# Top-256 selection from signs made in place, and new orders in the prologue, the products and the FFN

## The edit

Once the threshold is known, ScalarE replaces each score tile by the sign of the scaled score less the threshold, in place, with the sum of the signs beside it. `select` then takes three passes of VectorE and one operation on a column: equality with zero times two, a running sum, and one comparison that writes the mask. Three tiles are done in front of attention, and tiles 5, 6 and 7 behind items 7 to 9, 13 to 15 and 19 to 21. The high and low parts of the mixer's output move from the last block to items 31 to 41, half of the output norm from block 7 to block 6, and GpSimd's two low weight parts two blocks earlier. In the prologue, two of VectorE's weighted sums become matmul rows. Every split product takes `act_hi` by `w_lo` second and `act_lo` by `w_hi` third, and waits for `act_lo` only ahead of that third term. In the down product VectorE accumulates ahead of the next low weight part.

```diff
@@ -71,8 +71,9 @@
 BITS_IN_V = (1, 1, 1, 2, 1, 1, 1, 2)
 BITS_IN_UNIT = {2: 2, 3: 2, 4: 2, 5: 2, 6: 3, 7: 2, 8: 2, 9: 3, 10: 3}
 assert sum(BITS_IN_V) + sum(BITS_IN_UNIT.values()) == BITS
-EARLY_SEL = (SEL0, SEL0 + 1)
-SELECT_FROM = {4: 2, 5: 13, 6: 29, 7: 36}
+EARLY_SEL = (SEL0, SEL0 + 1, SEL0 + 2)
+SELECT_FROM = {5: 7, 6: 13, 7: 19}
+MIX_AT = (31, 33, 37, 39)
 
 
 def column(i):
...
@@ -484,7 +485,7 @@
 
         ADA_EARLY = 2
         SCALE_ROWS, SCALE_SUMS = (0, 2, 4, 6), (1, 3, 5, 7)
-        SHIFT_ROWS, SHIFT_SUMS, SHIFT_COLS = (0, 2, 4), (1, 3, 5, 6), (7,)
+        SHIFT_ROWS, SHIFT_SUMS, SHIFT_COLS = (0, 2, 4, 5, 6), (1, 3), (7,)
 
 
 
...
@@ -713,7 +714,7 @@
             g.memset(dist_bias[0:CHUNK, T - CHUNK:T], MASKED).then_inc(dist_ready, 1)
             for n in range(5, N_UNITS):
                 unit_lo(n)
-            pool.wait_ge(c_taken, TT - 1)
+            pool.wait_ge(c_taken, TT - 3)
             for n in range(N_UNITS, N_UNITS + 2):
                 unit_lo(n)
 
...
@@ -1031,14 +1032,17 @@
                 if n < N_UNITS - 1:
                     unit_hi(n + 2)
                 else:
+                    act.wait_ge(bits_done, 1)
+                    for i in range(SEL0, TT):
+                        q, t_ = column(i), score[:, sel_at(i):sel_at(i) + keys(i)]
+                        A(t_, t_, ACT.Sign, scale=sign[:, q:q + 1], bias=thr_s[:, q:q + 1], accum_out=cnt[:, q:q + 1])\
+                            .then_inc(sel_signs, 1)
                     act.wait_ge(unit_done, 1 + U_PROJ + n + 2)
                 if n == MIX_AFTER - 2:
                     act.wait_ge(ln_var, 1)
                     A(ln_stat[:, 1], ln_stat[:, 1], ACT.Sqrt).then_inc(ln_rstd, 1)
                 if n == N_UNITS - 3:
                     act.wait_ge(mix_ready, MIX_CHUNKS)
-                if n == N_UNITS - 1:
-                    act.wait_ge(bits_done, 1)
                 if n == 12:
                     act.wait_ge(signs_done, len(SIGN_TILES) * BITS)
                 o = bank[1 - n % 2][:]
...
@@ -1087,12 +1091,11 @@
                 if i and it == 2:
                     act.wait_ge(cT_done, i)
                     A(act_hi[:, 6:8, (i - 1) * P:i * P], cT_bank, ACT.Copy).then_inc(c_hi, 1)
-                if i == TT - 1 and it < MIX_CHUNKS:
-                    b, a = divmod(it, 2)
-                    act.wait_ge(sel_done, N_TS)
+                if k in MIX_AT:
+                    b, a = divmod(MIX_AT.index(k), 2)
                     A(act_hi[:, b, a * HALF:(a + 1) * HALF], proj[:, S_AU + b, a * HALF:(a + 1) * HALF], ACT.Copy)\
                         .then_inc(s_hi, 1)
-                if k == 7 * ITEMS + 2:
+                if k == 6 * ITEMS + 2:
                     act.wait_ge(ob_var, 1)
                     A(o_ss[:, tiles(0)], o_ss[:, tiles(0)], ACT.Sqrt).then_inc(ob_rstd, 1)
             own.did(A(table[:], ones[:, 0:1], ACT.Sqrt))
...
@@ -1441,11 +1444,7 @@
 
             in_scale(0, 0, range(1))
             shift_add(1)
-            in_scale(0, 0, range(1, 3))
-            shift_add(2)
-            in_scale(0, 0, range(3, 4))
-            shift_add(3)
-            in_scale(0, 0, range(4, KT))
+            in_scale(0, 0, range(1, KT))
             lo_at(0)
             dve.wait_ge(ada_col, 2)
             own.did(v.tensor_tensor(mod_all[:, 0:KT], shift_cols, params[:, ROW_B_ADA:ROW_B_ADA + KT], ALU.add))
...
@@ -1686,27 +1685,23 @@
                 if out_at <= s_ < out_at + MIX_CHUNKS:
                     mixer_out(s_ - out_at)
             sign_settle()
-            own.did(v.tensor_tensor(thr_s[:], f32(thr[:]), sign[:], ALU.mult))
+            own.did(v.scalar_tensor_tensor(thr_s[:], f32(thr[:]), -1.0, sign[:], ALU.mult, ALU.mult))
 
             def select(i, step):
 
                 q, n = column(i), keys(i)
-                t1, eq = thr_s[:, q:q + 1], buf_b[:, 0:n]
-                same = junk[:, 0:n] if i in EARLY_SEL else act_region[:, 0, 0:n]
+                rank = buf_b[:, 0:n]
                 if step == 0:
-                    own.did(v.tensor_scalar(tile(i), tile(i), sign[:, q:q + 1], None, ALU.mult))
+                    dve.wait_ge(sel_signs, i - SEL0 + 1)
+                    own.did(v.tensor_scalar(rank, tile(i), 0.0, 2.0, ALU.is_equal, ALU.mult))
                 if step == 1:
-                    own.did(v.tensor_scalar(eq, tile(i), t1, 0.0, ALU.is_gt, ALU.add, accum_out=cnt[:, q:q + 1]))
-                    own.did(v.tensor_scalar(cnt[:, q:q + 1], cnt[:, q:q + 1], -1.0, float(TOPK), ALU.mult, ALU.add))
+                    own.did(v.tensor_tensor_scan(rank, ones[:, 0:1].broadcast_to([P, n]), rank, float(2 * n - 4 * TOPK),
+                                                     ALU.mult, ALU.add))
+                    own.did(v.scalar_tensor_tensor(need[:, q:q + 1], buf_b[:, n - 1:n], 0.5, cnt[:, q:q + 1],
+                                                   ALU.mult, ALU.subtract))
                 if step == 2:
-                    own.did(v.tensor_scalar(same, tile(i), t1, None, ALU.is_equal))
-                if step == 3:
-                    own.did(v.tensor_tensor_scan(eq, same, same, 0.0, ALU.bypass, ALU.add))
-                if step == 4:
-                    own.did(v.scalar_tensor_tensor(eq, eq, cnt[:, q:q + 1], same, ALU.is_le, ALU.mult))
-                if step == 5:
-                    v.scalar_tensor_tensor(sel_bias[:, sel_at(i):sel_at(i) + n], tile(i), t1, eq, ALU.is_le, ALU.subtract)\
-                        .then_inc(sel_done, 1)
+                    v.scalar_tensor_tensor(sel_bias[:, sel_at(i):sel_at(i) + n], rank, need[:, q:q + 1], tile(i),
+                                           ALU.is_gt, ALU.is_gt).then_inc(sel_done, 1)
                     dve.wait_ge(sel_done, i - SEL0 + 1)
 
             def biased(item):
...
@@ -1784,7 +1779,7 @@
 
             dve.sem_inc(bits_done, 1)
             for i in EARLY_SEL:
-                for step in range(6):
+                for step in range(3):
                     select(i, step)
             dve.wait_ge(dist_ready, 1)
             biased(0)
...
@@ -1795,11 +1790,12 @@
                 if it < BH:
                     combine(k)
                 for s_, at in SELECT_FROM.items():
-                    if at <= k < at + 6:
+                    if at <= k < at + 3:
                         select(s_, k - at)
-                if i == TT - 1 and it >= 2:
-                    b, a = divmod(it - 2, 2)
-                    dve.wait_ge(s_hi, SP_MIX + it - 1)
+                if k - 2 in MIX_AT:
+                    c_ = MIX_AT.index(k - 2)
+                    b, a = divmod(c_, 2)
+                    dve.wait_ge(s_hi, SP_MIX + c_ + 1)
                     v.tensor_tensor(act_lo[:, b, a * HALF:(a + 1) * HALF],
                                     proj[:, S_AU + b, a * HALF:(a + 1) * HALF],
                                     f32(act_hi[:, b, a * HALF:(a + 1) * HALF]), ALU.subtract).then_inc(s_lo, 1)
...
@@ -1809,9 +1805,9 @@
                     c_low(i - 1)
                 if it == 5:
                     ob_squares(i)
-                if k == 7 * ITEMS + 1:
+                if k == 6 * ITEMS + 1:
                     ob_variance(0)
-                if k == 7 * ITEMS + 4:
+                if k == 6 * ITEMS + 4:
                     ob_scale(0)
             dve.wait_ge(pool_lo, N_UNITS + 2)
             dve.sem_inc(lo_ready, N_UNITS + 2)
...
@@ -1955,8 +1951,9 @@
                 if not last:
                     with loop(dve, KT // 2) as j:
                         for r in range(2):
+                            dve.wait_ge(unit_done, 3 + ug + 2 * n + 2 * j + r)
+                            accumulate(2 * j + r, 2 + r)
                             lo_next(ug + 2 * n, j, 2, r)
-                            accumulate(2 * j + r, 2 + r)
                     dve.wait_ge(acc_added, 2 + (g + 1) * KT)
 
             def last_add(a, d):
...
@@ -2056,15 +2053,16 @@
                     i = tr(bank[1 + t % 2][:, k * P:(k + 1) * P], yT[:, t, k * P:(k + 1) * P], identity[:])
                 i.then_inc(xT_done, 1)
 
-            def piece_row(o, t, src):
+            def piece_row(o, t, src, last=False):
 
                 for h in range(2):
-                    mm(o[0:1, half(h)], c_col[:, t:t + 1], src[:, half(h)], start=t == 0, stop=False)
+                    i = mm(o[0:1, half(h)], c_col[:, t:t + 1], src[:, half(h)], start=t == 0, stop=last)
+                return i
 
             def sum_row(o, src):
 
                 for h in range(2):
-                    i = mm(o[0:1, half(h)], ones[:, 0:1], src[:, half(h)], start=False, stop=True)
+                    i = mm(o[0:1, half(h)], ones[:, 0:1], src[:, half(h)], start=False, stop=src is ada_sum)
                 return i
 
             def scale_piece(n):
...
@@ -2075,7 +2073,7 @@
             def shift_piece(n):
                 t = SHIFT_ROWS[n]
                 pe.wait_ge(shift_loaded[t], 32)
-                piece_row(bank[1], t, act_region[:, KT + t, :])
```

(86 more changed lines are left out.)

## The program it belongs to

```python
def dsa_attention(q, k, v, qi, ki, wi):
    topk = min(TOPK_MAX, s // 4)                      # 256
    def block(args):                                  # 128 queries at a time
        idx_logits = jnp.einsum('bthd,bsd->bths', qiblk, ki)
        score = jnp.einsum('bth,bths->bts', wiblk * idx_scale, jax.nn.relu(idx_logits))
        score = jnp.where(allowed[None], score, -jnp.inf)
        _, sel = lax.top_k(score, topk)
        ...                                           # softmax over the selected keys, times v

def first_block(x, c, ...):
    for l in range(DEPTH):                            # 2
        mod = silu(c) @ w_ada[l] + b_ada[l]
        shift, scale, gate = jnp.split(mod, 3, axis=-1)
        h = rms_norm(x, g_pre[l]) * (1.0 + scale) + shift
        proj = h @ w_in[l]
        ...
    return x

def hybrid_layer(...):
    ...
    x = layer_norm(ALPHA * x + mix @ w_out, ln1_g, ln1_b)
    gate, up = jnp.split(x @ w_gu, 2, axis=-1)
    return layer_norm(ALPHA * x + (silu(gate) * up) @ w_down, ln2_g, ln2_b)
```

## Where the time went without the edit

| | before |
|---|---|
| time, median of 3 runs (lowest, highest) | 2176.67 us (2175.03, 2178.06) |
| the profiled execution: its time, its span | 2183.36 us, 2181.6 us |
| TensorE matmuls busy in the span | 2116.1 us (97%) |
| VectorE / ScalarE / GpSimd busy | 1091.1 us (50%) / 748.2 us (34%) / 178.2 us (8%) |
| chain that ended last: TensorE / VectorE / ScalarE | 83% / 7% / 5% |
| 0 to 55 us (prologue): TensorE busy, VectorE busy, DMA share | 39.50 us, 34.42 us, 0.81 |
| 1120 to 1130 us (block 0): TensorE busy, VectorE busy, granted clock | 7.83 us, 7.98 us, 0.56 |
| 1130 to 1170 us (blocks 1 and 2): the same | 35.87 us, 32.33 us, 0.85 |
| 1170 to 1300 us (blocks 2 to 7): the same | 122.67 us, 102.01 us, 1.00 |
| 1300 to 1360 us (end of attention, output product): the same | 53.02 us, 29.67 us, 0.97 |

### One profiled run, no edit

The page is one execution under the profiler, slowest core; times in us unless marked ns, Lnnn a source line. Parts: engine busy times, 40 slices in busy tenths (PEclk is TensorE's granted clock), DMA queues, the critical chain, the costliest instruction groups (busy, mean ns, idle before and its releaser), DMA issues.

```text
span 2181.6 us, 25881 instructions
## 1 busy us (share of the span) xinstructions
PE 2116.1 (97%) x9838; PEld 1687.4 (77%) x9838; DVE 1091.1 (50%) x1703; ACT 748.2 (34%) x1191; POOL 178.2 (8%) x159
## 2 busy tenths in 40 slices
PE   7999999999999999999989998999999999999998
PEld 3888888878888877588866667778788888888876
DVE  6743463664234373887887784573412221222146
ACT  4311124432112443665756664332111111111133
POOL 1000002300000231021200000310000000000000
PEclk8999999999999999999989999999999999999999
DMA  8532333222111432111100003221211121112131
GB/s 293 162 116 92 103 106 87 78 68 68 48 48 48 126 90 87 45 27 29 49 20 1 1 20 116 87 68 53 63 48 43 44 58 48 39 48 58 46 128 78
DMA packets 222093, 154.75 MB, mean 71 GB/s; under 512 B 6566, under 2 KB 209463, under 8 KB 221879
## 3 DMA queue, kind: packets, MB, share of 16 engines
q1 hardware_dynamic: 215392, 134.53, 20.3%
q0 software_dynamic: 4608, 16.78, 2.4%
q10 hardware_dynamic: 2006, 2.31, 0.3%
HBM read 145.21 MB, written 8.39 MB: 70 GB/s over the span
## 4 chain that ended last, share of the span: by engine, by line
PE 83%; DVE 7%; ACT 5%; issue 2%; SPq 1%; DMA 1%; POOL 1%; DVEq 0%; ACTq 0%; POOLq 0%
PE pair L2155 36%; PE pair L2172 18%; PE pair L2605 8%; PE pair L2358 4%; PE pair L2213 3%; PE pair L2492 3%; PE pair L2391 2%; PE pair L2460 2%; ACT proj L1007 2%; PE pair L2474 1%; DVE act_region L1725 1%; PE pair L2184 1%; PE pair L2379 1%; SPq L520 1%; DVE w_lo L1341 1%
## 5 line engine op out<-in xcount | busy, mean ns | idle before, releaser
L1347 DVE TENSOR_TENSOR w_lo<-w_raw,w_hi 128x1024 fp32r<-128x1024 f32 x101 | 123.7, 1225 | 673.4 <-ACT w_hi L786 673.1
L786 ACT ACTIVATE w_hi<-w_raw 128x1024 fp32r<-128x1024 f32 x102 | 108.2, 1061 | 804.1 <-PE pair L2155 623.1
L2155 PE MATMUL pair<-act_hi,w_hi 128*128 128x512 f32 x1168 | 361.4, 391 | 1.8 <-ACT v_all L947 1.8
L2155 PE MATMUL pair<-act_lo,w_hi 128*128 128x512 f32 x1168 | 359.6, 389 | 0.0
L2155 PE MATMUL pair<-act_hi,w_lo 128*128 128x512 f32 x1168 | 359.6, 389 | 0.0
L2155 PEld LDWEIGHTS pair<-act_hi,w_hi 128*128 128x128 f32 x1168 | 218.9, 188 | 48.9 <-ACT v_all L947 2.2
L2155 PEld LDWEIGHTS pair<-act_lo,w_hi 128*128 128x128 f32 x1168 | 219.2, 188 | 45.6
L2155 PEld LDWEIGHTS pair<-act_hi,w_lo 128*128 128x128 f32 x1168 | 219.2, 188 | 45.6
L2172 PE MATMUL pair<-act_hi,w_hi 128*128 128x512 f32 x608 | 244.4, 402 | 4.0 <-DVE act_lo L1360 2.0
L2172 PE MATMUL pair<-act_hi,w_lo 128*128 128x512 f32 x608 | 238.6, 392 | 0.0
L2172 PE MATMUL pair<-act_lo,w_hi 128*128 128x512 f32 x608 | 238.4, 392 | 0.0
(11 more groups left out here) (416 smaller groups left out, 3149.1 us busy)
## 6 DMA issues: line engine op xcount, KB each, us to landing
w_raw<-w_in SPq DMA_DIRECT2D x76, 512.0 KB, 3.8
w_raw<-w_out SPq DMA_DIRECT2D x48, 512.0 KB, 3.8
w_raw<-w_gu SPq DMA_DIRECT2D x48, 512.0 KB, 3.8
w_raw<-w_down SPq DMA_DIRECT2D x24, 384.0 KB, 3.1
act_region<-w_ada SPq DMA_DIRECT2D x16, 512.0 KB, 13.8
sq<-w_ada POOLq DMA_DIRECT2D x16, 512.0 KB, 4.0
sq_sum<-w_ada POOLq DMA_DIRECT2D x16, 512.0 KB, 4.9
yT<-x SPq DMA_DIRECT2D x8, 512.0 KB, 7.3
```

Of the source, the lines that this page charges most:

```text
L786: A(w_hi[s_][:], w_raw[s_][:], ACT.Copy).then_inc(hi_ready, 1)
L1347: v.tensor_tensor(w_lo[s_][:], w_raw[s_][:], f32(w_hi[s_][:]), ALU.subtract)\
L2155: i = mm(bank[pair][:, h * HALF:(h + 1) * HALF], w[slot][:, k, :], a[:, k, h * HALF:(h + 1) * HALF], start=(k == 0 and w is w_hi and a is ...
```

## Expected

TensorE was taken to bound projections and products, sharing the path with VectorE in front of and inside attention. Gains of 7 + 2 + 2 + 2 = 13 us off 2176.67 gave 2164 us, range 2155 to 2174.

## Measured

About level: a run takes 0.28% less time than it did.

| | before | changed | ratio (95% interval) |
|---|---|---|---|
| time, median of 20 runs each | 2178.73 us | 2173.39 us | 0.9972 (0.9966 to 0.9978) |
| the profiled execution: its time, its span | 2183.36 us, 2181.6 us | 2173.24 us, 2170.4 us | |

The change makes the kernel faster by 0.28%: 6.1 us of 2178.73 us by the ratio, 4.8 to 7.4 us by its interval. The forecast gain was 13 us. The two profiled spans lie 11.2 us apart, more than the medians: the profiled execution of before is 4.6 us above its median, so a difference of these two traces holds some luck.

A forecast was written before the change was run, and what follows sets the result against it.

The forecast's parts named there:

- attention, forecast at 9 us of gain: Inside attention: 7 us back from VectorE's saved passes, plus 2 us from moving mixer's parts and half the norm.
- half of VectorE's 14 us of saved passes: Inside attention: four tiles' passes cost about 26 us, the three that stay about 12; half should come back, 7 us.
- one running sum of 2.03 us: Inside attention, before the change: the 896-column running sum in the chain, cited as selection work on the path.
- The mixer's parts and the norm: Last block of attention: moving the mixer's parts and half of the norm out of it adds 2 us of gain.
- In front of attention: Before the first logits: nothing expected; three new tiles take about 8.5 us against 8.9 for two old, ScalarE's signs hide.
- The running sum with a true multiplication: Selection: running sum takes twice as long, attention starts 3 us late, blocks 1 to 3 add 6 us; about 2182 us.
- The prologue: Prologue: TensorE waited 4.1 us for VectorE's sum; two more matmul rows give part back, 2 us net.
- The order of the three terms: Split products: two waits of 2.7 us for act_lo, and smaller ones, shrink when that term goes last; about 2 us.
- The order in the down product: Down product: accumulating ahead of the next low weight part gains nothing, as no wait there names the accumulation.

## Looking back

### Why the prediction was right in its sign and wrong in its size

**The main cause.** The kernel became 0.28% faster (6.1 us) because of the new orders in the prologue, the products and the FFN; the new selection, the named core of the change, brought nothing as it was placed. With the old selection and the new orders the ratio to the kernel before was 0.9966 (0.9953 to 0.9978), against 0.9972 (0.9966 to 0.9978) for the whole change, and attention lasted 200.5 us against 203.1 us under the same clock. The intervals overlap, so that the selection costs time, and not only brings none, rests on the traces alone.

**The step that failed: attention, forecast at 9 us of gain, cost 2.6 us.** The forecast took half of VectorE's 14 us of saved passes as time won. That share was guessed from one running sum of 2.03 us that stood in the chain of work that ended last. But the new form keeps each tile's running sum at its old length (2.02 us for the same 896 columns), so that row priced work that the change does not save. The chain of the kernel before also held passes that it does save; in blocks 4 to 6 these two (the rank test and the count of keys above the threshold):
```profile
1233.40 1.16 DVE buf_b L1706
...
1256.37 1.21 DVE buf_b L1699 x2
```
Even these 2.4 us did not come back, as the first point shows. Two things were wrong.
- In blocks 4 to 6 the old passes were mostly hidden behind TensorE. The three passes at the old items took 6.3 us of VectorE's work out of these blocks, which became 0.2 us shorter. Taking the selection out of them altogether, 14.4 us of work, made them 3.1 us shorter: about a fifth comes back, and not a half. With the three passes 2.9 us of cost remained, nearly all of it at the two items behind the running sums (5.7 and 7.6 us instead of 5.0 and 5.6 us).
- The work was also moved. In blocks 1 to 3 an item lasts 1.5 to 5 us, and VectorE works through its queue in order, so a running sum of 1.75 to 2.28 us stands between an item's combination and the next item's maxima. These blocks grew from 54.5 to 60.0 us. In a pair of kernels with the three passes and nothing else moved inside attention, they took 60.0 us with the passes in these blocks and 55.3 us with them at the old items; the kernels' ratios were 0.9982 and 0.9956.

**The mixer's parts and the norm, forecast at 2 us of the 9.** Together with GpSimd's two low weight parts, which moved with them, they did win 2.6 us in the last block (39.7 to 37.0 us under the same clock), and cost 2.9 us in blocks 4 to 6, where they went. The forecast priced only the place that they left.

**In front of attention, forecast at nothing: right.** ScalarE's six signs ran from 1100.5 to 1106.2 us under the last projection unit, three tiles took VectorE 8.1 us (1101.29 to 1109.37 us), and it still idled 1.11 us for the first logits.

**The running sum with a true multiplication, the way to be slower: did not happen.** It took 0.96 us for 384 columns and 2.28 us for 1024, as the old one did. The Trainium skill ("DVE: opcode table, instruction layouts, handler registers and perf-mode slots", section 6, "Datapath and trigger behaviour") states that the built-in scan routes each result back to an earlier stage and "runs at half throughput". The traces agree: 2.06 us per 1000 more columns for the sum, old or new, against 1.03 us for the new mask pass (0.62 to 1.28 us from 384 to 1024).

**The prologue, forecast at 2 us: about right.** With the old prologue alone put back the first product started 1.95 us later and the ratio was 0.9986 instead of 0.9972, which is 3 us, but the two intervals overlap (0.9973 to 0.9999, and 0.9966 to 0.9978). Much of the 1.95 us is clock: behind the 4.2 us in which TensorE idled for VectorE's sum, its four matmuls of that sum took 3.17 us instead of 1.88 us, at half clock (1.2 of 2.4 GHz), and from 35 to 60 us the mean granted clock was 0.80 instead of 0.93.

**The order of the three terms, forecast at 2 us: not run alone.** Not every split product got the new order: the last projection units in front of attention and the looped groups of the down product keep the old one. In the list of TensorE's waits, those of the products with the new order for `act_lo` fell from 5.1 to 0.7 us, but those for `w_lo` at one of these lines grew from 2.4 to 4.2 us and one of 1.2 us for `act_hi` appeared. What the other parts leave of the gain, 6.1 + 2.6 - 3.0 - 3.8 = 1.9 us, is an estimate for it; it mixes ratios with traces and is within their scatter.

**The order in the down product, forecast at nothing: 3.8 us.** This term was missed. The forecast said that no wait there named the accumulation. The list of waits had 3.6 us in three waits of 1.2 us, put down to ScalarE's high part. That part ended last by the profile, 0.3 us behind the accumulation, but it was made for the following unit. With the accumulation put last again the three waits returned, the looped groups of the down product took 438.6 us in the trace, as before the change, instead of 434.8 us, and the ratio went from 0.9972 (0.9966 to 0.9978) to 0.9994 (0.9984 to 1.0005).

So two errors partly cancelled in the sum: 9 us forecast for attention became a loss of 2.6 us, and 3.8 us were missed in the FFN. That the kernel came out faster is in part luck, as more than half of the measured gain has the size of a term that the forecast put at nothing.

### What to carry to other kernels

Work on an engine that shares the path is worth what the stage that holds it gives back: take the stage's length with and without that work, and not a share of the busy time, and price the place to which work goes as well as the one it leaves. In an engine's in-order queue the length of one instruction against the length of an item counted for more here than the sum of passes: 6.3 us of short passes gave back 0.2 us, and the two running sums that stayed cost 2.7 us. Where a wait names a producer, check in the code that the waiting instruction needs that very buffer; an earlier signal of the same wait can be the true one.

### What the runs showed of the hardware that was not expected

A VectorE operation on one column with its operands in SBUF took 2.41 us instead of 0.22 us while GpSimd made two low weight parts, and ended 0.02 us behind them. In the kernel before the same operation took 1.89 us in the last block, where GpSimd's work then stood, and again ended 0.02 us behind it (GpSimd, then VectorE, before):
```profile
1288.51 4.68 POOL L698 TENSOR_TENSOR w_lo<-w_raw,w_hi 128x1024 fp32r<-128x1024 f32 x2 [183.18 <-DVE params_wpool L1748]
```
```profile
1291.32 1.89 DVE L1737 SCALAR_TENSOR_TENSOR den_r<-den,den_r,lam 128x1 f32<-128x1 f32 x1
```
The Trainium skill ("SBUF — State Buffer", section "SBUF: two separate sides") states that a VectorE operation with two SBUF inputs and a GpSimd operation that reads SBUF share one port pair as an exclusive lock, held for a whole instruction. The traces agree with these end times, and VectorE's reciprocal just ahead, with one input, took its usual 0.16 us while GpSimd was at work. In the changed kernel TensorE waited 1.3 us at that item.
